# A fused two-block network on one core: the first projection block after five norms multiplies un-normed x; modulation loads and the step-size series are moved

**Trace summary.** One profiled execution on the slowest core, in us unless ns is written; L12 is line 12 of the kernel. 1 busy time (PEld: TensorE's weight loads), 2 busy tenths in 40 slices (PEclk: granted clock), 3 DMA queues, 4 the chain that ended last, 5 costly groups with the idle time before them and its releaser, 6 DMA issues.

```text
span 1574.7 us, 28063 instructions
## 1 busy us (share of the span) xinstructions
PE 1445.0 (92%) x11049; PEld 1391.6 (88%) x11049; DVE 965.7 (61%) x1641; ACT 756.4 (48%) x1160; POOL 380.3 (24%) x316
## 2 busy tenths in 40 slices
PE   5979999989899999989988889999999987999998
PEld 4979998988889999989888878999997976899997
DVE  5797868557656664479565556774453556666442
ACT  2524455574353443465663444564343634466333
POOL 1436774304300000166451402802010000200000
PEclk9889999999899999999999999999999999999999
DMA  9944553233735754645210003665533500365540
GB/s 340 371 138 142 180 161 108 81 107 129 241 127 198 243 164 149 207 123 151 90 54 1 1 28 108 192 182 178 184 120 108 187 28 24 105 192 187 176 145 27
DMA packets 202471, 223.61 MB, mean 142 GB/s; under 512 B 7608, under 2 KB 197723, under 8 KB 200317
## 3 DMA queue, kind: packets, MB, share of 16 engines
q1 hardware_dynamic: 201072, 220.67, 43.9%
q10 hardware_dynamic: 1293, 1.47, 0.3%
HBM read 221.07 MB, written 1.05 MB: 141 GB/s over the span
## 4 chain that ended last, share of the span: by engine, by line
PE 76%; DVE 11%; ACT 6%; DMA 3%; issue 2%; POOL 1%; DVEq 0%; SPq 0%; ACTq 0%
PE acc L578 18%; PE acc L580 18%; PE acc L579 18%; PE acc L516 2%; DVE GB L1547 2%; PE acc L517 2%; PE acc L523 2%; DMA ADR<-in_w_ada_mix 2%; PE pm L641 1%; ACT whi L451 1%; DMA raw<-in_w_ffn_in 1%; PE pm L635 1%; PE pm L2064 1%; POOL AM L924 1%; DVE spt L1476 1%
## 5 line engine op out<-in xcount | busy, mean ns | idle before, releaser
L578 PE MATMUL acc<-HH,whi 128*128 128x256 f32 x1728 | 497.7, 288 | 27.2 <-DVE UP L1461 9.1
L451 ACT ACTIVATE whi<-raw 128x1024 fp32r<-128x1024 f32 (+2 forms) x380 | 379.8, 1030 | 283.7 <-PE acc L580 219.1
L579 PE MATMUL acc<-HL,whi 128*128 128x256 f32 x1728 | 492.8, 285 | 0.0
L580 PE MATMUL acc<-HH,wlo 128*128 128x256 f32 x1728 | 492.5, 285 | 0.0
L461 DVE TENSOR_TENSOR wlo<-raw,whi 128x1024 fp32r<-128x1024 f32 (+2 forms) x292 | 337.6, 1187 | 207.2 <-ACT whi L451 204.7
L578 PEld LDWEIGHTS acc<-HH,whi 128*128 128x128 f32 x1728 | 335.6, 194 | 34.2 <-issue 19.0
L579 PEld LDWEIGHTS acc<-HL,whi 128*128 128x128 f32 x1728 | 335.8, 194 | 0.3 <-issue 0.2
L580 PEld LDWEIGHTS acc<-HH,wlo 128*128 128x128 f32 x1728 | 335.5, 194 | 0.0
L461 POOL TENSOR_TENSOR wlo<-raw,whi 128x1024 fp32r<-128x1024 f32 x88 | 214.1, 2451 | 430.5 <-ACT whi L451 403.2
L578 PE MATMUL acc<-HIDH,whi 128*128 128x256 f32 x688 | 195.7, 284 | 6.4 <-ACT whi L451 4.5
L580 PE MATMUL acc<-HIDH,wlo 128*128 128x256 f32 x688 | 195.4, 284 | 0.0
(11 more groups left out here) (475 smaller groups left out, 2417.4 us busy)
## 6 DMA issues: line engine op xcount, KB each, us to landing
raw<-in_mlp_w SPq DMA_DIRECT2D x64, 1024.0 KB, 5.5
raw<-in_w_in SPq DMA_DIRECT2D x36, 1024.0 KB, 5.3
raw<-in_w_ffn_in SPq DMA_DIRECT2D x22, 1024.0 KB, 5.5
raw<-in_a_w_in SPq DMA_DIRECT2D x16, 1024.0 KB, 5.6
raw<-in_b_w_in SPq DMA_DIRECT2D x12, 1024.0 KB, 5.4
ADR<-in_w_ada_mix SPq DMA_DIRECT2D x8, 1024.0 KB, 8.0
ADR<-in_w_ada_ffn SPq DMA_DIRECT2D x8, 1024.0 KB, 9.4
raw<-in_w_ssm_out SPq DMA_DIRECT2D x8, 1024.0 KB, 5.4
```

The costliest lines, as they stand in the source:

```text
L451: act.activation(whi[:, (s.t0 + 2 * u + h) % 4, 0:k], raw[:, place(s, b, u) % 4, 0:k, h * P:h * P + P], ACT.Copy).then_inc(hi_ready, 1)
L578: pe.matmul(acc[:, q, 0:T], whi[:, slot, i], hh, start=first and i == 0, stop=False)
L579: pe.matmul(acc[:, q, 0:T], whi[:, slot, i], hl, start=False, stop=False)
L580: m = pe.matmul(acc[:, q, 0:T], wlo[:, slot, i], hh, start=False, stop=final and i == k - 1)
```

**Timings so far.**

- median of 3 runs: 1577.16 us (1573.33 to 1579.45)
- profiled execution: 1576.73 us, span 1574.7 us
- mean granted TensorE clock: 0.964 of full speed
- PE busy: 1445.0 us, 92%
- DVE busy: 965.7 us, 61%
- ACT busy: 756.4 us, 48%
- POOL busy: 380.3 us, 24%
- chain that ended last, by engine: PE 76%, DVE 11%, ACT 6%, DMA 3%, issue 2%, POOL 1%

**Task.**

```python
x = x + gate * mixer_sublayer(rms_norm(x, w) * (1 + scale) + shift)   # scale, shift, gate = adaln(c)
x = x + gate * ffn_sublayer(rms_norm(x, w) * (1 + scale) + shift)     # norm "ffn" -> w_ffn_in
x = rms_norm(x, final_norm_w)                                          # norm "final" -> a_w_in
# second block, layer i = 0, 1; m = gated delta (i = 0) or GLA (i = 1) of x
x = _layernorm(DEEPNORM_ALPHA * x + m, ln1_g[i], ln1_b[i])             # "ln1_i" -> mlp_w1[i]
a = relu(x @ mlp_w1[i])
x = _layernorm(DEEPNORM_ALPHA * x + (a * a) @ mlp_w2[i], ln2_g[i], ln2_b[i])   # "ln2_0" -> b_w_in
# in the mixer: dt = softplus(dt_raw + dt_bias), a decay exp(-exp(a_log) * dt) of the state scan
```

**Patch.** Five norms (ffn, final, ln1_0, ln2_0, ln1_1) get a new first block. ACT writes x times the norm's gain (GHI), DVE its low half (GLO), while the section before is still ending; the first block multiplies them, and two more columns that hold the gain and the shift, and DVE afterwards applies the mean, the inverse root and the shift to the block's results (scale_first). The second block is now the one that uses HH and HL tile by tile. The sums over features are taken of three or one part sums and the last two tiles; the variance comes from the sum of squares less the squared mean, and the dummy matmuls at these norms are gone. For three norms a pass of 16 matmuls over HH and HL and eight POOL additions (pe_shift, pool_shift) take the mean out of the residual x, which is now kept multiplied by ALPHA. In the opening the first four w_ada_mix blocks are loaded to the raw buffers, and the last accumulation and the sums come in two halves. The softplus series of the step sizes goes from DVE to POOL. Some buffers move. The diff, cut:

```diff
--- before.py
+++ after.py
+    for k in ("conv_b", "conv_a", "xbc", "z", "g", "conv_out", "ssm_out", "w_out", "ffn_in", "a_qkv", "mlp1_0", "mlp1_1"):
         SEC[k].flat = True
+    EARLY = {"ffn": "ffn_in", "final": "a_qkv", "ln1_0": "mlp1_0", "ln2_0": "b_qk", "ln1_1": "mlp1_1"}
+    NORM_OF = {s: n for n, s in EARLY.items()}
     ADA_PLAN = {"ssm_out": (0, 1, 1, 1, 1, 0, 0, 0),
                 "ffn_in": (0, 1, 0, 1, 0, 1, 0, 1) + (0,) * 14}
 
...
+                    dst = dst.rearrange("p (k c) -> p k c", k=2)
                 sp.dma_start(dst, ada_src(name, b)).then_inc(landed[gb % 4], 16)
 
-            load_ada(0)
-            load_ada(1)
+            for n in range(4):
+                load_ada(n)
             sp.dma_start(XIN[:], a["x"][0].rearrange("(t p) d -> p t d", p=P)).then_inc(x_in, 16)
...
             def body(b, u, last, j):
                 for h in range(2):
+                    if s.name in NORM_OF and eng is not nc.gpsimd and b == 0:
+                        continue
                     if split and not last:
                         split(eng, s, b + 1, u + 1, h)
                     elif split and next_ahead:
...
@@ -537,7 +552,10 @@
 
             def body(b, u, last, j, only=(0, 1)):
                 k = kt_of(s, u)
-                if ready and (b == 0 if s.flat else u == 0):
+                if s.name in NORM_OF and b == 0:
+                    pe_early(pe, NORM_OF[s.name])
+                    return
+                if ready and b == (1 if s.name in NORM_OF else 0):
                     pe_first(pe, s, rhs, ready, b, u, j)
                     return
...
+        def pe_early(pe, name):
+            n, mean, nm, src = NORM[name]
+            s, g, hi, lo, w = SEC[EARLY[name]], 8 * RANK[name], GHI[name], GLO[name], width(name)
+            o0 = SEC[BEFORE[name]].o0 + 4
+            place_ = [(h, (s.t0 + h) % 4, out_slot(s, 0, h)) for h in range(2)]
+            for h in range(2):
+                pe.wait_ge(hi_ready, s.t0 + h + 1)
+                pe.wait_ge(raw_used, 2 * s.w0 + h + 1)
+            late = 2 if SEC[BEFORE[name]].chunks > 1 else 0
+            pe.wait_ge(acc_free, s.o0 + late + 1)
+
+            def with_hi(h, slot, q, ks):
+                for k in ks:
+                    pe.wait_ge(g_hi, g + k + 1)
+                    pe.matmul(acc[:, q, 0:w], whi[:, slot, k], hi[:, k, 0:w], start=k == 0, stop=False)
+            with_hi(*place_[0], range(6))
+            px, ps = parts(name)
+            pe.wait_ge(part_ok, PARTS[name] + (2 if mean else 1))
+            for i, t_ in enumerate(ps):
+                pe.matmul(pm[:, 1, 0:T], ones, t_, start=i == 0, stop=False)
+            if mean:
+                for i, t_ in enumerate(px):
+                    pe.matmul(pm[:, 0, 0:T], ones, t_, start=i == 0, stop=False)
+                for k in (6, 7):
+                    pe.wait_ge(acc_free, o0 + k + 1)
+                    m = pe.matmul(pm[:, 0, 0:T], ones, X[:, k], start=False, stop=k == 7)
+                m.then_inc(n_mean, 1)
+            for k in (6, 7):
+                pe.wait_ge(n_sq, 8 * n + k + 1)
+                m = pe.matmul(pm[:, 1, 0:T], ones, SQX[:, k], start=False, stop=k == 7)
+            m.then_inc(n_sum, 1)
+            with_hi(*place_[0], (6, 7))
+            pe.wait_ge(acc_free, s.o0 + late + 2)
+            with_hi(*place_[1], range(8))
+            for h, slot, q in place_:
+                for k in range(8):
+                    pe.matmul(acc[:, q, 0:w], wlo[:, slot, k], hi[:, k, 0:w], start=False, stop=False)
+            for h, slot, q in place_:
+                for k in range(8):
+                    pe.wait_ge(g_lo, g + k + 1)
+                    m = pe.matmul(acc[:, q, 0:w], whi[:, slot, k], lo[:, k, 0:w], start=False, stop=k == 7)
+                m.then_inc(w_used, 1)
+
+        def pe_shift(pe, name):
+
+            pe.wait_ge(n_hl, 8 * HN[name] + 8)
+            ones_r = maskf[:, P:2 * P].bitcast(F32R)
+            for k in range(DT):
+                pe.matmul(pm[:, 0, 0:T], ones_r, HH[:, k], start=k == 0, stop=False)
+                m = pe.matmul(pm[:, 0, 0:T], ones_r, HL[:, k], start=False, stop=k == DT - 1)
+            m.then_inc(n_mean, 1)
+
+        def act_shift(act, name):
+            act.wait_ge(n_mean, MEANS_SHIFT[name])
+            act.activation(NR[:, 0], pm[:, 0, 0:T], ACT.Copy, scale=-ALPHA / D).then_inc(n_std, 1)
+        MEANS_SHIFT = {"final": 2, "ln1_0": 4, "ln2_0": 6}
+        STDS_SHIFT = {"final": 5, "ln1_0": 7, "ln2_0": 9}
+
+        def pool_shift(pool, name):
+            pool.wait_ge(n_std, STDS_SHIFT[name])
+            pool.wait_ge(full_ok, FULL[name] - 8)
+            for k in range(DT):
+                pool.tensor_tensor(X[:, k], X[:, k], NR[:, 0], ALU.add).then_inc(full_ok, 1)
...
+        def act_first(act, name, ks):
+
+            n, g = NORM[name][0], 8 * RANK[name]
+            o0 = SEC[BEFORE[name]].o0 + 4
+            for k in ks:
+                act.wait_ge(acc_free, o0 + k + 1)
+                act.activation(SQX[:, k], X[:, k], ACT.Square).then_inc(n_sq, 1)
+                act.activation(GHI[name][:, k, 0:T], X[:, k], ACT.Copy, scale=gain(name, k)).then_inc(g_hi, 1)
+
+        def act_columns(act, name):
+            for i, c_ in enumerate(columns(name)):
+                act.activation(GHI[name][:, :, T + i], c_, ACT.Copy)
...
+                            act.wait_ge(part_ok, PARTS[name] + 1)
+                        act_first(act, name, range(6))
+                    elif b == last:
+                        act_first(act, name, (6, 7))
+                else:
+                    if b == last and name == "ffn":
+                        for h in range(2):
+                            split_hi(act, SEC["ffn_in"], 0, 0, h)
+                    act_first(act, name, (2 * b, 2 * b + 1))
+            return more
+
+        def low_halves(v, c, name, ks):
+            for k in ks:
+                v.wait_ge(g_hi, 8 * RANK[name] + k + 1)
+                v.scalar_tensor_tensor(GLO[name][:, k, 0:T], X[:, k], gain(name, k), GHI[name][:, k, 0:T].bitcast(F32),
+                                       ALU.mult, ALU.subtract).then_inc(g_lo, 1)
+
...
+                c.link(v.tensor_tensor(dst, src[:, 0:3], src[:, 3:6], ALU.add))
+
+            def more(b):
+                if not isinstance(b, int):
+                    return
+                if long_:
+                    if b == last - 3 and mean:
+                        v.wait_ge(acc_free, s.o0 + 4 + 6)
+                        six(SQX[:, 0:3], X)
+                        c.link(v.tensor_tensor(SQX[:, 0], SQX[:, 0], SQX[:, 1], ALU.add))
+                        v.tensor_tensor(NR[:, 0], SQX[:, 0], SQX[:, 2], ALU.add).then_inc(part_ok, 1)
+                    elif b == last - 1:
+                        if name != "final":
+                            low_columns(v, name)
+                        low_halves(v, c, name, range(6))
+                        v.wait_ge(n_sq, 8 * n + 6)
+                        six(SQX[:, 0:3], SQX)
+                        c.link(v.tensor_tensor(SQX[:, 0], SQX[:, 0], SQX[:, 1], ALU.add))
+                        v.tensor_tensor(SQX[:, 0], SQX[:, 0], SQX[:, 2], ALU.add).then_inc(part_ok, 1)
+                    elif b == last:
+                        low_halves(v, c, name, (6, 7))
+                else:
+                    if b == 0:
+                        low_columns(v, name)
+                    if b == last - 1:
+                        if mean:
+                            v.wait_ge(acc_free, s.o0 + 4 + 6)
+                            v.tensor_tensor(XP[:], X[:, 0:3], X[:, 3:6], ALU.add).then_inc(part_ok, 1)
+                        v.wait_ge(n_sq, 8 * n + 6)
+                        v.tensor_tensor(SQX[:, 0:3], SQX[:, 0:3], SQX[:, 3:6], ALU.add).then_inc(part_ok, 1)
+                        if name == "ffn":
...
+        def scale_first(v, c, name):
+
+            s, mean = SEC[EARLY[name]], NORM[name][1]
+            for h in range(2):
+                q = acc[:, out_slot(s, 0, h)]
+                tile_done(v, s, 0, h)
+                wb = WB[:, 2 * h:2 * h + 2]
+                if name != "final":
+                    c.link(v.tensor_copy(wb, q[:, T:T + 2]))
+                if mean:
+                    c.link(v.scalar_tensor_tensor(q[:, 0:T], NR[:, 0], wb[:, 0:1], q[:, 0:T], ALU.mult, ALU.add))
+                if name == "ln2_0":
+                    c.link(v.tensor_tensor(q[:, 0:T], q[:, 0:T], NR[:, 1], ALU.mult))
+                    v.tensor_scalar(q[:, 0:T], q[:, 0:T], wb[:, 1:2], None, ALU.add).then_inc(scaled, 1)
+                else:
+                    v.tensor_tensor(q[:, 0:T], q[:, 0:T], NR[:, 1], ALU.mult).then_inc(scaled, 1)
+
+        def evac_ready(eng, s, b, h):
+            if s.name in NORM_OF and b == 0:
+                eng.wait_ge(scaled, 2 * RANK[NORM_OF[s.name]] + h + 1)
+            else:
+                tile_done(eng, s, b, h)
...
+                    act.wait_ge(n_xc, XC0[name] + k + 1)
```

(170 more changed lines are left out.)

209 lines of the change are left out of this document (109 added, 100 removed).

**Forecast.** PE was taken to bind where the change acts, except at the opening, one late conv_a evacuation and each norm. Opening 4, series 7 and norms 8 us sum to 19 off 1577.2, so 1558 us; range 1545 to 1571.

**Effect.** The kernel needs nearly the same time, 0.48% less.

The changed kernel took 1566.26 us, median of 4 runs (1564.70 to 1569.33); the kernel before, median of 4 runs, 1576.38 us. The ratio is 0.9952, 95% interval 0.993 to 0.9974: about 8 us faster, with 4 to 11 us inside the interval; the two medians lie 10.1 us apart. Forecast were 19.

What follows compares the result with a forecast made beforehand.

Steps and rivals of the forecast that it cites:

- the opening: Start of the kernel: four more loads in flight and halving the last modulation step with its sums gain 4 us.
- the series: Softplus series moved to POOL: PE's 9.1 us wait at conv_a goes, about 2 us wait at xbc comes; 7 us gained.
- 8 net for the norms: All five norms: 7 + 2 + 0 + 0 + 2 = 11 us, less 3 us for crowded ACT and DVE work.
- Norm ffn: At norm ffn the new first block runs through the norm; the second block ends about 7 us earlier.
- Norm final: At norm final the second block ends 4 us earlier, less a centring pass of about 2 us: 2 us gained.
- a blanket 3 us for crowding: Last blocks before each norm: crowded ACT and DVE work may delay weight splits, 3 us off the norms' gain.
- The three norms with a mean: ln1_0, ln2_0, ln1_1: second block 1.5 to 2 us earlier each, centring passes about 2 us; net 0, 0 and 2.
- The way to the slower side: Second block starves at all five norms, centring adds, POOL's series holds xbc as long as before: 1586 us; slower 0.05.

**Why the prediction was wrong.**

The direction and the range (1545 to 1571 us) held; the size did not. Forecast were 19 us off, in three terms: 4 for the opening, 7 for the series, 8 net for the norms. About 8 us came (ratio 0.9952, 0.993 to 0.9974; medians 1576.38 and 1566.26 us). **As far as the runs can tell, what made the kernel faster is the norms**: with the opening and the softplus series put back as they were, the ratio was 0.995 (0.993 to 0.997), the same. **Two things kept it from being more.** Opening and series, forecast at 11 us together, had brought 0.6 us by the norm ffn, as PE's lead ran into its next wait for POOL both times. And the norm final took 7.3 us where 2 had been forecast as a gain; so the norms brought 6.2 us in the profile (lead 0.6 to 6.8 us), although the other four came close to their forecast or above it.

- **Opening, forecast 4 us; 4.8 at the first HH, none of it left at conv_a.** The 4.8 us are in part luck. The loads brought 1.6 us, not about 3, and the sums 2.9 us, because they ran at a granted clock of 1.00 instead of 0.51 and not because half of them was hidden. In the seven profiles with the new opening the first HH came 2.8 to 4.9 us earlier, and 1.7 us earlier in one with the old opening. What failed is the step from there to the end. The next joint of PE is not DVE's but POOL's: 32 small matmuls for the step sizes need POOL's copy of H. H took 20.64 us in four of the six profiles that had the new opening and these matmuls in their place, PE idled 2.3 us, and the matmuls then took about 7 us at a granted clock of 0.50 instead of 3.66 us. In the other two H took about 18 us, PE did not idle, and 3.6 and 4.0 us of the lead stayed. With those matmuls moved behind one block of conv_a the wait and the slow matmuls were gone and the kernel took 1557.99 us (ratio 0.9897, 0.9859 to 0.9935).
- **Series, forecast 7 us, under 1 measured.** The wait of 9.1 us for a conv_a product did go, as forecast. What failed is the price of the same series on POOL, put at 2 us of delay without a working: it held POOL for 14.9 us, and PE waited 8.1 us for weights that POOL splits behind it. With six of the seven middle terms of the series left out the wait fell to 2.8 us and the kernel took 1559.60 us (ratio 0.9894, 0.9856 to 0.9931). The chain of waits had shown one engine late; the other engine's queue had to be costed in full, with its next user.
- **Norm ffn, forecast 7 us, 6.6 measured.** The new first block runs through the norm, and the second block waits for the DVE chain, as the sum had it.
- **Norm final, forecast +2 us with its centring pass, -7.3 measured.** This is the step that missed most. Three costs were not in it, or only in a blanket 3 us for crowding. First, the new block needs a PSUM tile that DVE's last residual frees; that residual stood behind six low halves and three sums, and PE waited 4.9 us. Second, those low halves took 6.73 us, as POOL split weights at the same time; 2.46 us without that. Third, the granted clock was 0.66 for 10 us after that wait and again for the 10 us around the centring pass, against 1.00 before, and the pass took 3.8 us; at the full clock it took 2.15, as the forecast had it. With only this norm's first block put back and the centring pass kept, the loss at this norm was 1.8 us instead of 7.3, and the kernel took 1559.84 us (ratio 0.9907, 0.9883 to 0.9931). So about 5.5 us of the 7.3 are the new form of the block here and what follows from it. That figure has a spread: four profiles with the same code at this norm lost 7.3, 7.3, 7.4 and 5.8 us there, so it is 4.0 to 5.5 us, and differences of 1.5 us between single profiles show nothing. Holding POOL's splits back until all of DVE's sums were done did not help: PE then waited 5.3 us for the weights (ratio 0.9954, 0.993 to 0.9977). With 4 instead of 16 centring matmuls 4.5 us came back at this norm (ratio 0.9925, 0.9895 to 0.9954). The two figures, 5.5 and 4.5 of 7.3, overlap and do not add: the 10 us around the centring pass ran at the full clock in both. How much of the loss is PE's wait and how much the slow clock is not separated.
- **The three norms with a mean, forecast 0, 0 and 2 us, measured 2.3, 2.9 and 2.4** between the residual ahead of each and the section behind it. Two were undersized, by 2.3 and 2.9 us; the gated delta section between final and ln1_0 lost a further 1.0 us.
- **The way to the slower side** named starvation at all five norms and POOL's series holding xbc up as long as before. The second half came true; the first at one norm only.

How much of the rest of a single profile's lead is the opening's luck and how much the change cannot be said from one profile each; the ratios above are from 4 to 12 runs each. The intervals of the kernels with the matmuls moved, the series shortened and the norm final put back only just touch the changed kernel's; that of the short centring pass overlaps it. Not tried: the opening alone, or the series alone, on the kernel before.

**What to carry to other kernels.**

A lead is worth only what the next joint lets through: follow it to the next wait of the binding engine, on every engine that feeds it, before it is booked. Work moved off a late engine must be costed on the new one together with the work queued behind it. When work is moved ahead of a boundary, look at what else the same engine owes there: here a residual that frees the accumulator stood behind it.

**What the runs showed of the hardware.**

A DVE operation on SBUF tiles that starts while POOL splits a weight tile ran to about the end of that split. With POOL splitting at 2.4 us each, a 128x256 addition of two SBUF tiles on DVE took 2.47 us instead of 0.42. Even small ones did, a cast with one input among them: DVE in the changed kernel, beside POOL's splits of 101.11 to 110.48 us:

```profile
101.32 2.22 DVE L1772 CAST DATH<-dat 128x64 fp32r<-128x64 f32 x1
103.57 2.33 DVE L1773 TENSOR_TENSOR DATL<-dat,DATH 128x64 fp32r<-128x64 f32 x1
```

The same two took 0.20 and 0.23 us before. The Trainium skill ("SBUF — State Buffer", Who interferes with whom) calls the pair of ports that DVE and GpSimd share an exclusive lock for a whole instruction, taken by DVE operations with two SBUF inputs or in a two-port mode. The traces agree: operations that read PSUM and one SBUF tile, as DVE's taps of the convolution on xbc, took 0.47 to 0.48 us each beside POOL's splits from 113.77 us on, as in the kernel before.

It works the other way too, and over more than one DVE operation. The first of POOL's eight operations for H, beside back-to-back work of DVE, in the changed kernel and in the one before:

```profile
43.51 6.27 POOL L967 TENSOR_SCALAR H<-ACC,MOD 128x256 f32<-128x256 f32 x1 [37.42 <-DVE HL L956]
48.26 4.01 POOL L713 TENSOR_SCALAR H<-ACC,MOD 128x256 f32<-128x256 f32 x1 [42.14 <-DVE HL L705]
```

It took 6.3 us in six of the nine profiles and 4.0 in three; with nothing beside it an operation of this kind took 1.03 us (at 975 us in the kernel before). Those 2.3 us make most of the difference between an H of 20.64 us and one of about 18, and in the kernels with the 32 matmuls in their place they went with PE's idle time of 2.3 us, in every profile. So a shift of one engine by some 2 us decided over 3 to 5 us of lead, in some profiles and not in others.
